# Stick-breaking attention: exp(z) taken from the first pass instead of a second logits matmul, work moved between engines, and one conditioning layer computed later

## The chip, the cores and the metric

One Trainium2 chip, all 8 cores. Each core computes 2 of the 16 sequences and does not talk to the others. The metric is the device time of the slowest core in microseconds, the median of the runs.

## The reference

A trunk of two layers on x (16, 2048, 1024). The conditioning `silu(c) @ ada_w + ada_b` gives a shift, a scale and a gate for each layer. Layer 0 has a pooling mixer and a spatial gating; layer 1 has a chunked gated linear attention and the stick-breaking attention, 8 heads of width 128. Each layer projects its normed input, mixes, multiplies by a SiLU gate, projects back and adds to the residual. The part that the change rewrites is this:

```python
def stick_breaking(q, k, v):
    scale = Dh ** -0.5
    for i in range(S // SB_QBLOCK):
        z = jnp.einsum('bthd,bshd->bhts', q[:, q0:q1], k[:, :q1]) * scale
        strict = np.arange(q1)[None, :] < np.arange(q0, q1)[:, None]
        log_beta = jax.nn.log_sigmoid(z)
        log_1m = jnp.where(strict, jax.nn.log_sigmoid(-z), 0.0)
        after = lax.cumsum(log_1m, axis=3, reverse=True) - log_1m
        w = jnp.where(strict, jnp.exp(log_beta + after), 0.0)
        outs.append(jnp.einsum('bhts,bshd->bthd', w, v[:, :q1]))
```

With L = ln(1 + exp z), the weight is w = exp(z - L - the sum of L over the later keys). That is also exp(z) times exp(-L - that sum).

## The kernel before, in words

The program is written as one list of operations for each engine. A helper class, `Prog`, finds from each operation's `reads` and `writes` which earlier ones it must wait for, and emits one semaphore for each engine. Nothing is reordered: an engine works through its list in the order in which the Python code records it, and an instruction that waits holds up all that stand behind it on its engine. Two conditions are of use here: a write waits for the last write and for all readers of that buffer; and a PSUM bank is a buffer.

A core does both sequences of layer 0 and then both of layer 1, with a barrier between. Each sequence of a layer has five stages: a front end (norm, transpose to `hT`), half 1, an output projection (`outproj`, L527 to L535), half 2, another output projection. `odd_half2` is the second half of layer 1, the stick-breaking attention.

It goes head by head. `step1_pieces` projects q, k and v for a head in 12 pieces, 3 for each block of 512 positions: 8 matmuls of 512 columns for q (L1079) or k (L1089), or 32 of 128 columns for v (L1100), each followed by an evacuation of PSUM bank 7 by VectorE (L1082, L1092, L1103). The pieces of head hh + 1 are strewn into the loop of head hh, one in every third iteration (`every`), before `stA`; the last head has none.

`step2` runs over 40 tiles of a head. A tile is 128 keys by 512 queries (qg is the group of queries, n the tile within the group, jb the block of keys, from the last to the first). The groups have 4, 8, 12 and 16 tiles. The first four tiles of a group lie on the diagonal and have 128, 256, 384 and 512 columns (from `c0` on); n is 0 in the first. The loop is pipelined by hand:

```python
            for m in range(T + 2):
                if 0 <= m - 1 < T: stC(tiles[m - 1])
                if m + 1 < T:      stZ(tiles[m + 1])
                if 0 <= m - 2 < T: stO(tiles[m - 2])
                if pieces and m >= 2 and (m - 2) % every == 0: pieces.pop(0)()
                if m < T:          stA(tiles[m])
                if 0 <= m - 1 < T: stX(tiles[m - 1])
```

`stZ` computes the logits into bank t % 2 (L1128, with the mask L1132 on the diagonal). `stA` takes exp of them into `e_` (L1140, f32, one of three buffers by t % 3) and then L = ln(1 + e) into `L_` (L1142, bf16), and keeps R, the sum of L over the tiles done, in one of two bf16 buffers on GpSimd (L1148, L1153, L1157). `stC` computes z again in bank 2 + t % 2 (L1165), subtracts the triangular sum of L (L1169) and the sum R of the tiles before (L1174), and masks on the diagonal (L1178). `stX` takes exp of that into `w_` (L1189, bf16, t % 2); in a group's first tile GpSimd clears the columns before c0 first (L1187). `stO` accumulates w times v into the output bank (L1197). After a group's last tile it also projects the gate (8 matmuls, L1204), takes its SiLU by three activations (`silu_gate`, L1044 to L1046) and multiplies twice on VectorE (L1209, L1212).

`ada_layer(l)` computes the conditioning of layer l: 6 items, each with two weight loads on GpSimd's queue into the ring `wr` of 6 buffers, 16 matmuls (L390), an add on VectorE, and four small transposes or a copy. Its loads run one item ahead. `prologue` does it for both layers, before the constants (`even_consts`) and the first front end (L467).

Of the kernel before, what the change touches and what calls it, by code (L numbers as in the profile page):

```python
# [9 lines left out]
AF = mybir.ActivationFunctionType  # L10
ALU = mybir.AluOpType
# [202 lines left out]
class MK:  # L214
# [122 lines left out]
    def prologue(self):  # L337
        P, d, NSEQ = self.P, self.d, self.NSEQ
        idf, idb = self.ident_f, self.ident_b
# [3 lines left out]
             reads=['ident_f'], writes=['ident_f'])  # L343
# [24 lines left out]
        gf = self.Gfin  # L368
        fg = d["final_g"]
        P.dma('sp', gf[:], bass.AP(fg.tensor, fg.offset, [[0, 128], [1, D]]), writes=['Gfin'], key='Gfin')  # L370
        for l in range(self.nlayers):
            self.ada_layer(l)

    def ada_layer(self, l):
        P, d, NSEQ = self.P, self.d, self.NSEQ
# [672 lines left out]
    def odd_half2(self, b, hook):  # L1048
# [7 lines left out]
        eb = self.f32[0:3]  # L1056
# [52 lines left out]
        def step2(hh, ws, pieces):  # L1109
# [25 lines left out]
            def stA(tl):  # L1135
                t, n, N, c0 = tl['t'], tl['n'], tl['N'], tl['c0']
                zb = t % 2
                pbZ = banks[zb]
                e_, L_ = eb[t % 3], Lb[t % 3]
                P.op('act', lambda e: e.activation(e_[:, c0:512], pbZ[:, c0:512], AF.Exp), reads=[('psum', zb)],  # L1140
                     writes=[('f32', t % 3)])
                P.op('act', lambda e: e.activation(L_[:, c0:512], e_[:, c0:512], AF.Ln, bias=1.0),  # L1142
                     reads=[('f32', t % 3)], writes=[('b16', t % 3)])
                if n < N - 1:
                    R_ = Rb[t % 2]
                    rk = ('b16', 5 + t % 2)
                    if n == 0:
                        P.op('pool', lambda e: e.tensor_copy(R_[:, c0:512], L_[:, c0:512]), reads=[('b16', t % 3)],  # L1148
                             writes=[rk])
                    else:  # L1150
                        pc0 = tl['prev']['c0']
                        Rp = Rb[(t - 1) % 2]
                        P.op('pool', lambda e: e.tensor_tensor(R_[:, pc0:512], Rp[:, pc0:512], L_[:, pc0:512],  # L1153
                                                               op=ALU.add),
                             reads=[('b16', 5 + (t - 1) % 2), ('b16', t % 3)], writes=[rk])
                        if pc0 > c0:
                            P.op('pool', lambda e: e.tensor_copy(R_[:, c0:pc0], L_[:, c0:pc0]),  # L1157
                                 reads=[('b16', t % 3), rk], writes=[rk])

            def stC(tl):  # L1160
                t, n, c0, qg, jb = tl['t'], tl['n'], tl['c0'], tl['qg'], tl['jb']
                cb = 2 + t % 2
                pbC = banks[cb]
                L_ = Lb[t % 3]
                P.op('pe', lambda e: e.matmul(pbC[:, c0:512], kT[:, jb * 128:(jb + 1) * 128],  # L1165
                                              qT[:, qg * 512 + c0:(qg + 1) * 512], start=True, stop=False),
                     reads=[('kT', p, jb // 4), ('qT', p, qg)], writes=[('psum', cb)])
                last = (n == 0) and (not tl['diag'])
                P.op('pe', lambda e: e.matmul(pbC[:, c0:512], negTri, L_[:, c0:512], start=False, stop=last),  # L1169
                     reads=['negTri', ('b16', t % 3)], writes=[('psum', cb)])  # L1170
                if n >= 1:
                    pc0 = tl['prev']['c0']
                    Rp = Rb[(t - 1) % 2]
                    P.op('pe', lambda e: e.matmul(pbC[:, pc0:512], negOnes, Rp[:, pc0:512], start=False,  # L1174
                                                  stop=(not tl['diag'])),
                         reads=['negOnes', ('b16', 5 + (t - 1) % 2)], writes=[('psum', cb)])
                if tl['diag']:
                    P.op('pe', lambda e: e.matmul(pbC[:, c0:c0 + 128], idb, NEGtri, start=False, stop=True),  # L1178
                         reads=['ident_b', ('NEGm', 0)], writes=[('psum', cb)])

            def stX(tl):
                t, n, c0 = tl['t'], tl['n'], tl['c0']
                cb = 2 + t % 2
                pbC = banks[cb]
                w_ = wb[t % 2]
                if n == 0 and c0 > 0:
                    P.op('pool', lambda e: e.memset(w_[:, 0:c0], 0.0), reads=[('b16', 3 + t % 2)],  # L1187
                         writes=[('b16', 3 + t % 2)])
                P.op('act', lambda e: e.activation(w_[:, c0:512], pbC[:, c0:512], AF.Exp),  # L1189
                     reads=[('psum', cb), ('b16', 3 + t % 2)], writes=[('b16', 3 + t % 2)])  # L1190

            def stO(tl):
                t, n, N, qg, jb, c0 = tl['t'], tl['n'], tl['N'], tl['qg'], tl['jb'], tl['c0']
# [67 lines left out]
    def build(self):  # L1261
# [5 lines left out]
        for b in range(NSEQ):  # L1267
# [2 lines left out]
            st = {}  # L1270
            self.mark('L0 s%d pool' % b)
            self.even_half1(b, lambda: st.update(ow=self.load_ow(d["even_out_w"][0:1024, :])))
            self.mark('L0 s%d out1' % b)
            self.outproj(0, b, st['ow'][0], st['ow'][1], d["x"][b], 'xin', self.xs[b], 'xs', final=False)
            self.mark('L0 s%d sgu' % b)
# [56 lines left out]
```

How the kernel before makes its waits and increments, by code:

```python
        def emit(eng_name, e):  # L166
            for op in self.streams[eng_name]:
                for p in op.waits:
                    if p.dma_key is not None:
                        e.wait_ge(dsem[p.dma_key], 16 * p.dma_n)
                    else:
                        e.wait_ge(esem[p.eng], p.sigcount)
                ins = op.fn(e)
                if op.dma_key is not None:
                    ins.then_inc(dsem[op.dma_key], 16)
                elif op.signaled:
                    ins.then_inc(esem[eng_name], 1)
            if eng_name == 'sp':
                for k, n in final_dma.items():
                    e.wait_ge(dsem[k], 16 * n)
```

## Time and profile before

| | us |
|---|---|
| median of 3 runs (lowest, highest) | 4456.04 (4452.24, 4627.42) |
| the profiled execution | 4454.44 |
| its span, from the first to the last instruction | 4452.7 |
| spans of its 8 cores | 4434.5 to 4452.7 |
| stick-breaking half, sequence 0, about | 2050 to 2810 |
| stick-breaking half, sequence 1, about | 3580 to 4348 |

Busy time of an engine is time in which it executed something. Idle time before an instruction is put down to the event that ended it. TensorE's granted clock is given as a share of full speed, 1.00 being 2.4 GHz and 0.50 being 1.2 GHz. All times are of core 5, the slowest. A duration in a timeline that covers several instructions has their number behind it.

### The profile page before, as it was taken

What the parts mean: (1) busy time and instruction counts of PE and PEld (TensorE: products, weight loads), DVE (VectorE), ACT (ScalarE), POOL (GpSimd) and SP (SyncE); (2) the same over time, 40 slices, a digit from 0 to 9 for tenths busy, and PEclk for the clock granted to TensorE, in tenths of its full rate; (3) what the DMA queues carried; (4) which work ended last, traced back from release to release, by engine and by line L of the source; (5) the groups of instructions that cost most, each with busy time, mean ns of one, the idle gap of its engine ahead of it and who ended that gap; (6) DMA issues with size and microseconds to landing.
All of it is one profiled execution on the core that took longest, in us unless ns stands there. A gap on an engine that the chain in (4) does not pass through costs nothing.

```text
span 4452.7 us, 60261 instructions; the slowest of 8 cores (4434.5 to 4452.7 us)
## 1 busy us (share of the span) xinstructions
PE 3385.7 (76%) x19232; PEld 1870.9 (42%) x19232; DVE 1293.6 (29%) x2479; ACT 1791.7 (40%) x3635; POOL 1077.0 (24%) x1462
## 2 busy tenths in 40 slices
PE   6696795886894877777887777747788787887875
PEld 3443542434443554533443443245555343444432
DVE  1464424454333222233111111442222321111105
ACT  0320311311203333313676667343333156666672
POOL 2140030130211011111443444101111134344440
PEclk8799998998996888889999999978988999899998
DMA  9427125443236021042211110530210513111104
GB/s 138 104 36 177 29 39 166 90 81 109 38 109 142 16 34 15 1 83 88 29 13 17 10 11 1 133 123 1 34 15 1 123 49 39 10 10 11 10 1 142
DMA packets 224738, 253.58 MB, mean 57 GB/s; under 512 B 91008, under 2 KB 174976, under 8 KB 224432
## 3 DMA queue, kind: packets, MB, share of 16 engines
q0 software_dynamic: 176928, 80.26, 16.2%
q1 hardware_dynamic: 47504, 169.48, 11.7%
q8 instruction: 163, 2.67, 0.2%
q14 instruction: 143, 1.17, 0.1%
HBM read 262.85 MB, written 67.11 MB: 74 GB/s over the span
## 4 chain that ended last, share of the span: by engine, by line
PE 49%; ACT 16%; DMA 14%; issue 10%; DVE 7%; POOL 2%; ACTq 0%; DVEq 0%; SPq 0%; POOLq 0%
DMA xs_scratch<-xt 6%; DMA xt<-xs_scratch 4%; PE bank L952 3%; ACT arena L1140 3%; PE bank L1100 3%; PE bank L1079 3%; ACT arena L1142 3%; PE bank L787 3%; DMA xt<-x 3%; PE bank L1204 3%; PE bank L791 3%; PE bank L730 2%; PE bank L1089 2%; PE bank L1169 2%; PE bank L1197 2%
## 5 line engine op out<-in xcount | busy, mean ns | idle before, releaser
L1153 POOL TENSOR_TENSOR arena<-arena 128x512 bf16<-128x512 bf16 (+3 forms) x512 | 500.8, 978 | 664.2 <-ACT arena L1142 531.5
L527 PE MATMUL bank<-ow,yT 128*128 128x512 bf16 x2048 | 488.6, 399 | 123.8 <-DVE tt L532 117.5
L1189 ACT ACTIVATE arena<-bank 128x512 bf16<-128x512 f32 (+3 forms) x640 | 333.8, 522 | 238.8 <-POOL arena L1187 92.6
L1140 ACT ACTIVATE arena<-bank 128x512 f32<-128x512 f32 (+3 forms) x640 | 335.7, 524 | 210.3 <-PE bank L1132 210.3
L1169 PE MATMUL bank<-arena 128*128 128x512 bf16 (+3 forms) x640 | 231.4, 362 | 238.6 <-ACT arena L1142 237.6
L1142 ACT ACTIVATE arena<-arena 128x512 bf16<-128x512 f32 (+3 forms) x640 | 361.9, 565 | 59.1 <-ACT arena L1140 0.4
L527 PEld LDWEIGHTS bank<-ow,yT 128*128 128x128 bf16 x2048 | 203.8, 102 | 407.6 <-issue 203.0
L467 PE MATMUL bank<-diag,xt 128*128 128x128 f32 x1024 | 178.5, 348 | 205.9 <-DVE diag L457 205.9
L1197 PE MATMUL bank<-arena 128*128 128x512 bf16 (+2 forms) x640 | 245.6, 384 | 75.9 <-ACT arena L1189 73.0
L535 DVE TENSOR_TENSOR xt<-tt,xt 128x512 f32<-128x512 f32 x256 | 178.2, 696 | 313.3 <-DMA xt<-xs_scratch 190.8
L467 PEld LDWEIGHTS bank<-diag,xt 128*128 128x128 f32 x1024 | 166.6, 256 | 219.9 <-issue 219.9
L1165 PE MATMUL bank<-arena 128*128 128x512 bf16 (+3 forms) x640 | 234.0, 366 | 0.0
L1169 PEld LDWEIGHTS bank<-arena 128*128 128x128 bf16 x640 | 63.8, 100 | 397.1 <-issue 373.0
L1128 PE MATMUL bank<-arena 128*128 128x512 bf16 (+3 forms) x640 | 229.2, 361 | 0.0
L1174 PE MATMUL bank<-arena 128*128 128x512 bf16 (+3 forms) x576 | 203.9, 354 | 0.0
L1209 DVE TENSOR_TENSOR tt<-bank,sg 128x512 f32<-128x512 f32 x64 | 44.2, 691 | 543.8 <-ACT sg L1046 538.4
L532 DVE TENSOR_TENSOR tt<-bank,Gb 128x512 f32<-128x512 f32 x256 | 175.1, 684 | 10.8 <-PE bank L527 10.6
L990 POOL CAST arena<-arena 128x256 bf16<-128x256 f32 x128 | 50.8, 397 | 460.4 <-DVE arena L987 460.4
L978 PE MATMUL bank<-arena 128*128 128x128 bf16 x256 | 58.1, 243 | 133.8 <-DVE arena L975 133.8
L952 PE MATMUL bank<-wr,hT 128*128 128x256 bf16 x1024 | 159.0, 322 | 0.0
L733 ACT ACTIVATE junk<-bank 128x512 bf16<-128x512 f32 x64 | 38.2, 597 | 294.7 <-PE bank L730 294.7
L1044 ACT ACTIVATE sg<-bank 128x512 f32<-128x512 f32 x128 | 75.8, 592 | 192.6 <-PE bank L1204 152.2
(186 smaller groups left out, 5923.0 us busy)
## 6 DMA issues: line engine op xcount, KB each, us to landing
xt<-xs_scratch SPq DMA_DIRECT2D x128, 512.0 KB, 3.8
xs_scratch<-xt SPq DMA_DIRECT2D x96, 512.0 KB, 4.5
xt<-x SPq DMA_DIRECT2D x64, 512.0 KB, 4.0
wr<-even_in_w POOLq DMA_DIRECT2D x40, 512.0 KB, 8.7
wr<-odd_in_w POOLq DMA_DIRECT2D x80, 256.0 KB, 8.1
out<-xt SPq DMA_DIRECT2D x32, 512.0 KB, 2.6
wr<-ada_w POOLq DMA_DIRECT2D x24, 512.0 KB, 18.9
ow<-even_out_w POOLq DMA_DIRECT2D x8, 1024.0 KB, 15.8
```

What stands on the lines that cost most here:

```text
L467: P.op('pe', lambda e: e.matmul(pb[:, (c % 4) * 128:(c % 4 + 1) * 128], xt[:, c * 128:(c + 1) * 128], diag[:], start=True, stop=True), rea ...
L527: P.op('pe', lambda e, pb=pb, j=j, dh=dh: e.matmul(pb[:, :], yT[:, j, i * 128:(i + 1) * 128], ow[:, j, dh * 512:(dh + 1) * 512], start=(j ...
L952: P.op('pe', lambda e: e.matmul(pbV[:, t2 * 256:(t2 + 1) * 256], hT[:, kc, i * 128:(i + 1) * 128], wv[:, kc, 0:256], start=(kc == 0), stop ...
L1128: P.op('pe', lambda e: e.matmul(pbZ[:, c0:512], kT[:, jb * 128:(jb + 1) * 128], qT[:, qg * 512 + c0:(qg + 1) * 512], start=True, stop=(not ...
L1140: P.op('act', lambda e: e.activation(e_[:, c0:512], pbZ[:, c0:512], AF.Exp), reads=[('psum', zb)], writes=[('f32', t % 3)])
L1142: P.op('act', lambda e: e.activation(L_[:, c0:512], e_[:, c0:512], AF.Ln, bias=1.0), reads=[('f32', t % 3)], writes=[('b16', t % 3)])
L1153: P.op('pool', lambda e: e.tensor_tensor(R_[:, pc0:512], Rp[:, pc0:512], L_[:, pc0:512], op=ALU.add), reads=[('b16', 5 + (t - 1) % 2), ('b ...
L1165: P.op('pe', lambda e: e.matmul(pbC[:, c0:512], kT[:, jb * 128:(jb + 1) * 128], qT[:, qg * 512 + c0:(qg + 1) * 512], start=True, stop=Fals ...
L1169: P.op('pe', lambda e: e.matmul(pbC[:, c0:512], negTri, L_[:, c0:512], start=False, stop=last), reads=['negTri', ('b16', t % 3)], writes=[ ...
L1174: P.op('pe', lambda e: e.matmul(pbC[:, pc0:512], negOnes, Rp[:, pc0:512], start=False, stop=(not tl['diag'])), reads=['negOnes', ('b16', 5 ...
L1189: P.op('act', lambda e: e.activation(w_[:, c0:512], pbC[:, c0:512], AF.Exp), reads=[('psum', cb), ('b16', 3 + t % 2)], writes=[('b16', 3 + ...
L1197: P.op('pe', lambda e: e.matmul(pbO[:, oc0:512], vv[:, jb, :], wb[t % 2][:, oc0:512], start=(n == 0), stop=(n == N - 1)), reads=vkeys(p, j ...
```

## The change

It has four parts. `stC` no longer computes z again and no longer masks: the bank holds only the negative sums. `stX` takes exp of it into an f32 buffer `x_` (two, t % 2, buffers that this half did not use) on ScalarE, and VectorE multiplies it by `e_` into `w_`. The sum R moves from GpSimd to VectorE. And `ada_layer(1)` is recorded after the pooling half of sequence 0, before its output projection, no longer in the prologue.

```diff
--- before.py
+++ after.py
@@ -368,8 +368,7 @@
         gf = self.Gfin
         fg = d["final_g"]
         P.dma('sp', gf[:], bass.AP(fg.tensor, fg.offset, [[0, 128], [1, D]]), writes=['Gfin'], key='Gfin')
-        for l in range(self.nlayers):
-            self.ada_layer(l)
+        self.ada_layer(0)
 
     def ada_layer(self, l):
         P, d, NSEQ = self.P, self.d, self.NSEQ
@@ -1145,49 +1144,43 @@
                     R_ = Rb[t % 2]
                     rk = ('b16', 5 + t % 2)
                     if n == 0:
-                        P.op('pool', lambda e: e.tensor_copy(R_[:, c0:512], L_[:, c0:512]), reads=[('b16', t % 3)],
+                        P.op('dve', lambda e: e.tensor_copy(R_[:, c0:512], L_[:, c0:512]), reads=[('b16', t % 3)],
                              writes=[rk])
                     else:
                         pc0 = tl['prev']['c0']
                         Rp = Rb[(t - 1) % 2]
-                        P.op('pool', lambda e: e.tensor_tensor(R_[:, pc0:512], Rp[:, pc0:512], L_[:, pc0:512],
+                        P.op('dve', lambda e: e.tensor_tensor(R_[:, pc0:512], Rp[:, pc0:512], L_[:, pc0:512],
                                                                op=ALU.add),
                              reads=[('b16', 5 + (t - 1) % 2), ('b16', t % 3)], writes=[rk])
                         if pc0 > c0:
-                            P.op('pool', lambda e: e.tensor_copy(R_[:, c0:pc0], L_[:, c0:pc0]),
+                            P.op('dve', lambda e: e.tensor_copy(R_[:, c0:pc0], L_[:, c0:pc0]),
                                  reads=[('b16', t % 3), rk], writes=[rk])
 
             def stC(tl):
-                t, n, c0, qg, jb = tl['t'], tl['n'], tl['c0'], tl['qg'], tl['jb']
+                t, n, c0 = tl['t'], tl['n'], tl['c0']
                 cb = 2 + t % 2
                 pbC = banks[cb]
                 L_ = Lb[t % 3]
-                P.op('pe', lambda e: e.matmul(pbC[:, c0:512], kT[:, jb * 128:(jb + 1) * 128],
-                                              qT[:, qg * 512 + c0:(qg + 1) * 512], start=True, stop=False),
-                     reads=[('kT', p, jb // 4), ('qT', p, qg)], writes=[('psum', cb)])
-                last = (n == 0) and (not tl['diag'])
-                P.op('pe', lambda e: e.matmul(pbC[:, c0:512], negTri, L_[:, c0:512], start=False, stop=last),
+                P.op('pe', lambda e: e.matmul(pbC[:, c0:512], negTri, L_[:, c0:512], start=True, stop=(n == 0)),
                      reads=['negTri', ('b16', t % 3)], writes=[('psum', cb)])
                 if n >= 1:
                     pc0 = tl['prev']['c0']
                     Rp = Rb[(t - 1) % 2]
-                    P.op('pe', lambda e: e.matmul(pbC[:, pc0:512], negOnes, Rp[:, pc0:512], start=False,
-                                                  stop=(not tl['diag'])),
+                    P.op('pe', lambda e: e.matmul(pbC[:, pc0:512], negOnes, Rp[:, pc0:512], start=False, stop=True),
                          reads=['negOnes', ('b16', 5 + (t - 1) % 2)], writes=[('psum', cb)])
-                if tl['diag']:
-                    P.op('pe', lambda e: e.matmul(pbC[:, c0:c0 + 128], idb, NEGtri, start=False, stop=True),
-                         reads=['ident_b', ('NEGm', 0)], writes=[('psum', cb)])
 
             def stX(tl):
                 t, n, c0 = tl['t'], tl['n'], tl['c0']
                 cb = 2 + t % 2
                 pbC = banks[cb]
-                w_ = wb[t % 2]
+                e_, x_, w_ = eb[t % 3], xx[t % 2], wb[t % 2]
+                P.op('act', lambda e: e.activation(x_[:, c0:512], pbC[:, c0:512], AF.Exp), reads=[('psum', cb)],
+                     writes=[('f32', 3 + t % 2)])
                 if n == 0 and c0 > 0:
                     P.op('pool', lambda e: e.memset(w_[:, 0:c0], 0.0), reads=[('b16', 3 + t % 2)],
                          writes=[('b16', 3 + t % 2)])
-                P.op('act', lambda e: e.activation(w_[:, c0:512], pbC[:, c0:512], AF.Exp),
-                     reads=[('psum', cb), ('b16', 3 + t % 2)], writes=[('b16', 3 + t % 2)])
+                P.op('dve', lambda e: e.tensor_tensor(w_[:, c0:512], e_[:, c0:512], x_[:, c0:512], op=ALU.mult),
+                     reads=[('f32', t % 3), ('f32', 3 + t % 2), ('b16', 3 + t % 2)], writes=[('b16', 3 + t % 2)])
 
             def stO(tl):
                 t, n, N, qg, jb, c0 = tl['t'], tl['n'], tl['N'], tl['qg'], tl['jb'], tl['c0']
@@ -1270,6 +1263,8 @@
             st = {}
             self.mark('L0 s%d pool' % b)
             self.even_half1(b, lambda: st.update(ow=self.load_ow(d["even_out_w"][0:1024, :])))
+            if b == 0 and not one:
+                self.ada_layer(1)
             self.mark('L0 s%d out1' % b)
             self.outproj(0, b, st['ow'][0], st['ow'][1], d["x"][b], 'xin', self.xs[b], 'xs', final=False)
             self.mark('L0 s%d sgu' % b)
```

## Rows read from the trace of the kernel before

**Rows 1.** The page: busy time of each engine; chain that ended last, by engine.

```profile
PE 3385.7 (76%) x19232; PEld 1870.9 (42%) x19232; DVE 1293.6 (29%) x2479; ACT 1791.7 (40%) x3635; POOL 1077.0 (24%) x1462
...
PE 49%; ACT 16%; DMA 14%; issue 10%; DVE 7%; POOL 2%; ACTq 0%; DVEq 0%; SPq 0%; POOLq 0%
```

**Rows 2.** Busy time by stretch, the two stick-breaking halves; then clock, DMA share, GB/s.

```profile
2050.00:2810.00 760.00, 599.49 (x3471) 300.59 (x3469) 104.36 (x153) 524.34 (x1056) 326.62 (x444) 0.92 0.13 14
3580.00:4348.00 768.00, 607.33 (x3514) 305.43 (x3515) 109.77 (x162) 524.37 (x1056) 319.05 (x434) 0.92 0.13 14
```

**Rows 3.** Groups by shape, 2150 to 2750 us, ScalarE: busy, mean ns.

```profile
L1140 ACT ACTIVATE arena<-bank 128x512 f32<-128x512 f32 x174 | 102.6, 589 | 0.0
L1189 ACT ACTIVATE arena<-bank 128x512 bf16<-128x512 f32 x174 | 101.7, 585 | 23.7 <-PE bank L1174 22.2 <-PE bank L1178 1.5
```

**Rows 4.** Waits, 2150 to 2750 us: who waited for whom, total, times, longest.

```profile
ACT sg L1044 <- PE bank L1204: 59.8, 25, 3.3
...
ACT arena L1189 <- PE bank L1178: 39.9, 23, 2.7
ACT arena L1189 <- POOL arena L1187: 37.5, 26, 1.5
...
ACT arena L1189 <- PE bank L1174: 22.2, 54, 0.8
```

**Rows 5.** Timeline, full tiles around one piece: start, duration, instruction, [idle before].

```profile
2420.86 0.59 ACT L1140 ACTIVATE arena<-bank 128x512 f32<-128x512 f32 x1
...
2421.48 1.95 PE L1100 MATMUL bank<-wr,hT 128*128 128x128 bf16 x32
...
2423.53 0.69 DVE L1103 CAST arena<-bank 128x512 bf16<-128x512 f32 x1 [4.81 <-PE bank L1100]
2423.70 0.38 PE L1174 MATMUL bank<-arena 128*128 128x512 bf16 x1
...
2424.17 0.60 ACT L1189 ACTIVATE arena<-bank 128x512 bf16<-128x512 f32 x1 [0.31 <-PE bank L1174]
...
2426.12 0.38 PE L1169 MATMUL bank<-arena 128*128 128x512 bf16 x1 [0.32 <-ACT arena L1142]
...
2426.36 0.59 ACT L1140 ACTIVATE arena<-bank 128x512 f32<-128x512 f32 x1
...
2427.04 0.63 ACT L1142 ACTIVATE arena<-arena 128x512 bf16<-128x512 f32 x1
2427.58 0.58 ACT L1189 ACTIVATE arena<-bank 128x512 bf16<-128x512 f32 x1
...
2428.06 0.59 ACT L1140 ACTIVATE arena<-bank 128x512 f32<-128x512 f32 x1
```

**Rows 6.** Timeline, the end of one group of tiles and the start of the next.

```profile
2466.63 0.60 ACT L1044 ACTIVATE sg<-bank 128x512 f32<-128x512 f32 x1 [2.34 <-PE bank L1204]
...
2469.57 0.69 DVE L1212 TENSOR_TENSOR yT<-bank,tt 128x512 bf16<-128x512 f32 x1
...
2470.89 0.28 ACT L1189 ACTIVATE arena<-bank 128x128 bf16<-128x128 f32 x1 [1.44 <-POOL arena L1187]
...
2471.62 3.49 PE L1089 MATMUL bank<-hT,wr 128*128 128x512 bf16 x8
...
2477.30 0.58 ACT L1189 ACTIVATE arena<-bank 128x512 bf16<-128x512 f32 x1
```

**Rows 7.** Groups of instructions, whole span, VectorE.

```profile
L535 DVE TENSOR_TENSOR xt<-tt,xt 128x512 f32<-128x512 f32 x256 | 178.2, 696 | 313.3 <-DMA xt<-xs_scratch 190.8 <-DMA xt<-x 101.5 <-DVE tt L532 7.7
...
L975 DVE TENSOR_TENSOR arena<-bank,arena 128x128 bf16<-128x128 f32 x128 | 36.5, 285 | 176.5 <-PE bank L972 176.5
```

**Rows 8.** Timeline: conditioning of layer 1, first transposes, loads behind the pooling half.

```profile
65.34 3.41 PE L390 MATMUL bank<-wr,scT 128*2 128x256 bf16 x16
...
119.14 5.67 PE L467 MATMUL bank<-diag,xt 128*128 128x128 f32 x32 [9.30 <-DVE diag L457]
...
329.21 4.42 POOL L149 DMA_DIRECT2D wr<-even_in_w  x5
```

## The prediction

> **What bounds the kernel now.** I read the page first: PE is busy 76% of the span and makes up 49% of the chain that ended last, ACT 16% [rows 1]. A mean like that says nothing of one stage, so I went to the windows. The stick-breaking halves are two stretches of 760 and 768 us, a third of the span, each with PE busy 79%, ACT 69%, DVE 14%, POOL about 42% and a granted clock of 0.92 [rows 2]. Neither PE nor ACT is full, so the waits decide. ACT waits, in the 600 us window, for four things: 25 times for the gate matmuls (59.8 us), 23 and 54 times for the C bank (39.9 and 22.2 us), 26 times for POOL's memset (37.5 us) [rows 4].
>
> The timeline shows the beat. Call a tile's two first activations A and Ln (L1140, L1142), its last X (L1189), its PE group C (L1165 to L1178), its logits Z (L1128), its output matmul O (L1197). With no projection piece near, A, Ln, X start at 0, 0.68, 1.22 us and the next A at 1.69 to 1.70 [rows 5]. That is ACT's own pace: nothing but its queue and the dependence of Ln on A is in it. PE does five full matmuls, one starting every 0.216 us, 1.08 us in all, and sits waiting for Ln. Every third tile a piece of about 1.79 us is in PE's queue (32 matmuls of L1100, or 8 of L1079 or L1089 in 1.73). C of the tile then stands behind it, and X comes 0.31 us late [rows 5]. So three full tiles take 3 x 1.69 + 0.31 = 5.38 us.
>
> **The change, part by part.**
>
> *The logits matmul in C and the mask matmul.* PE loses 0.216 us a full tile. In the beat without a piece that is worth nothing, since PE waits there. Behind a piece it does bring C forward by 0.216, if the piece itself starts when it does now.
>
> *X in f32.* The same 512 columns out of PSUM cost 589 ns into f32 and 585 into bf16 [rows 3]. Nothing.
>
> *The new multiply on DVE.* A tensor_tensor on 512 f32 columns is 0.696 us, and 0.285 on 128 [rows 7], so 0.15 fixed and 1.07 ns a column. It lies between X and O. PE is in order, so C of the tile after next stands behind this O.
>
> *R on DVE.* No row shows a bf16 pair from SBUF on DVE. Its ends are 0.15 (only the fixed part) and 0.70 (as f32). I take 0.42, the fixed part and half of the rest, which is what bytes instead of columns would give, and near the middle of the ends. The Trainium skill ("VectorE: DVE Perf Modes", the perf-mode tier table) gives tensor_tensor on bf16 in SBUF half the f32 time at 2048 elements; no row of this case shows it. POOL is rid of it, but R on POOL held up only the memset, below.
>
> *The beat without a piece, after.* X(m-1) starts at 1.22 and ends at 1.80; R(m), ready at 1.41, is through by 1.83; the multiply runs 1.90 to 2.60; O starts at 2.74 with the hand-over of about 0.14 (L1169 follows Ln's end by 0.15). C(m+1) cannot start before Ln(m+1) ends at 3.00, so at 3.14 [rows 5]. Hidden, with 0.2 to spare. With R at 0.70 about 0.1 is left.
>
> *The beat with a piece.* This is where the sum is made. Take A(0) = 0, and the piece queued in that iteration. O(-2) now starts at 2.74 - 1.69 = 1.05 instead of 0.40, so the piece runs 1.27 to 3.03 (1.76, the mean of its kinds) instead of 0.62 to 2.41. C(0) is two matmuls, at 3.03 and 3.25, done at 3.63; X(0) starts at 3.72, not 2.91: 0.8 late where 0.3 was. DVE's queue holds, in the order of the code, the piece's evacuation, R(0), multiply(-1). The evacuation starts 0.26 behind PE's last matmul [rows 5], at 3.29, and takes 0.69; a following one may start about 0.08 before the end. R(0) runs 3.90 to 4.32, multiply(-1) 4.24 to 4.93. Until then nothing of it could start, though X(-1) ended at 1.80. Two engines wait for it. PE has O(-1) in its queue, at 5.07, with C(1) behind. ACT has A(2): it writes the same e buffer (three of them, t % 3) that multiply(-1) still reads, a reader that the old code did not have. A(2) wanted 3.72 + 0.47 = 4.19 and starts at 5.03. Ln(2) follows at 5.71 and X(1) at 6.25; C(1), done at about 5.9, is in time. A(3) starts at 6.72 instead of 5.38. Three tiles cost **1.34 us more**. Its O(1) starts at 7.76, again 1.05 behind A(3), so the next piece meets the same pattern. With R at 0.70 the two delays grow by 0.1 and 0.3: 1.7. With R at 0.15 it is 1.0.
>
> *The memset.* At a group's start X waits 1.44 us for POOL, whose memset stands behind R [rows 6, 4]. The new X does not touch w, so this wait goes; the multiply takes it over and has long been free of it. But the gate matmuls stand behind O of the group's last tile, which now waits 0.75 more for its multiply, and ACT's silu stands behind them (idle 2.34 now, 3.1 then). So 1.44 - 0.75 = 0.7 gained at each group end without pieces.
>
> *Group ends with a piece on both sides* (tiles 11 and 14, 23 and 26). Walked on from [rows 6]: the piece of tile 11 makes O(11) 1.6 late (X(11) by 0.5, then evacuation and multiply(10), multiply(11)); the silu starts at 2468.2 and not 2466.63; without the memset X(12) comes at 2471.2, where 2470.89 was. Then L1212 and R stand before multiply(12), O(12) and the piece behind it start 1.2 late, at 2472.8, and at this half-rate clock last 3.4. The evacuation, R and multiply(13) end at 2477.9; A(16) waits for that, and X(15) starts at 2479.2 where 2477.30 was: 1.9 late.
>
> *A head's sum.* Pieces lie at iterations 2, 5, ..., 35 of 42 (every third). Six lie in full tiles: 6 x 1.34 = 8.0. Two group ends: 3.8. At the head's start the same walk gives the shorter C at the half clock against the later evacuation, about -0.1. Together +11.7. Seven of eight heads have pieces: 14 x 11.7 = +164. The two last heads gain 3 x 0.7 each: -4. The clock is 0.92, so 16% of 91 us a head runs at half rate; there each dropped matmul is worth 0.43 and PE is nearer the end; I credit 1 us a head beyond the walks: -14. Sum **+146 us**.
>
> *The conditioning of layer 1.* PE gets to it at 65.34, and it is done 9.30 us before the first transposes at 119.14, at 109.84 [rows 8]. Without it they start near 71 (layer 0's gate rows, then the statistics), saving about 48. It now stands between the pooling half and the output projection of sequence 0. POOL reaches its loads at 329.21 [rows 8], 6.5 us before PE is through with the pooling, and they are the same twelve loads, at the pace that held PE before: 45 to 52 us of PE time. What hides elsewhere: the weights of the next half were loaded from there on and still have the 92 us of output projection. I take 0; ends -15 and +15.
>
> The profiled execution was 4454.4 us (span 4452.7), the median of the runs 4456.0, so no correction: 4454 + 146 = **4600 us**.
>
> **Rivals.** *(a) PE is the bound and the relief shows.* For it: 79% busy, and 5 x 3 x 0.216 + 1.79 = 5.03 of the 5.38 us. If multiply(m-1) reached PE in time also near pieces, the memset wait would go (37.5/600 x 1528 = 95 us), half of the C waits (62.1/600 x 1528 / 2 = 79), the gate matmuls would cost 64 x 0.75 = 48 more: 4454 - 126, about 4330 us. Against it: DVE's order of evacuation before multiply. *(b) DVE's latency is partly absorbed.* If PE or ACT catch up so that a piece costs 0.5 and not 1.34, the sum is +146 - 14 x (6 x 0.84 + 2 x 0.8) = +53: 4510 us. For it: small tiles leave slack that I walked only once. *(c) The clock falls.* PE would do 12 x 0.216 + 1.76 = 4.35 us in 6.72, 65%, where it had 93%. Rows only show 0.92 as the stage stands now, and a piece of 3.49 us instead of 1.73 right after a long wait [rows 6]. If two more of twelve pieces run at half rate, each adds 1.7: 14 x 3.4 = 48, at four 96: 4650 to 4700 us. The Trainium skill ("TensorE: Matmul & The Clock Gate", Part 1) says that the gate follows how busy PE has been, which speaks for this one and against the change; [rows 6] agrees, by the piece that takes twice its time after PE had waited. *(d) The move of the conditioning does not cost nothing* but its loads wait: +45 on top, 4645.
>
> **How the numbers follow.** The forecast 0.55, between 4530 and 4670 by R's ends, conditioning's ends and the credit; (a) 0.18; (b) 0.14; (c) 0.10; (d) 0.03. A measurement of this kernel can tell about 2%, 89 us, from no change. (a) lies under 4365; (b) within 4545; the rest above but a small part of the forecast: faster 0.18, same 0.16, slower 0.66. The range leaves out (a) and a little at the top: 4440 to 4720, 4440 since a mixture of (b) with a gain from the conditioning reaches there.
>
> **What would show it.** The two stick-breaking stretches at about 835 us each instead of 760. DVE's multiply waiting for nothing but its own queue behind L1082, L1092, L1103; ACT's A waiting for DVE about 0.8 us once per piece; O waiting for DVE, some 2 us per piece. No X waiting for POOL. The gate's wait 3.1 us instead of 2.34. PE first transposing near 71 us, and the first output projection starting 45 to 50 us later behind the pooling than now. Wrong if DVE's ops near a piece are not in this order, if A never waits for DVE, or if the granted clock in these stretches leaves 0.92 by more than 0.05.

## The result and the profile after

The changed kernel takes 4633.37 us in the median of 10 runs (4617.61 to 4853.05), the kernel before 4481.52 (4452.24 to 4752.22). The ratio is 1.0368, with a 95% interval of 1.0335 to 1.0401: slower by 3.7%. It and all ratios below compare only executions in which neither die had its clock lowered, so they do not equal the quotient of the medians. The profiled execution took 4637.47 us, its slowest core 4635.9, against 4454.44 and 4452.7 before: 183 us more.

The page of the changed kernel, busy times and then the chain that ended last:

```profile
PE 3333.0 (72%) x18073; PEld 1796.0 (39%) x18336; DVE 1855.2 (40%) x3871; ACT 1807.3 (39%) x3635; POOL 509.9 (11%) x710
...
PE 43%; DVE 15%; ACT 14%; DMA 13%; issue 12%; another core or an unknown queue 1%; POOL 1%; DVEq 1%; ACTq 0%; SPq 0%; POOLq 0%
```

PE's busy time fell by 53 us, DVE's rose by 562 and POOL's fell by 567. (18073 matmul records stand against 18336 weight loads, so 263 matmuls are missing from this trace, and a part of PE's fall is theirs.) In the chain DVE went from 7% to 15% and PE from 49% to 43% [rows 1]. The stick-breaking halves, by stretch (busy PE, PEld, DVE, ACT, POOL, then clock, DMA share, GB/s):

```profile
2070.00:2905.00 835.00, 560.10 (x2891) 252.98 (x2942) 381.08 (x834) 525.74 (x1042) 41.62 (x64) 0.91 0.12 14
3665.00:4530.00 865.00, 578.39 (x3071) 264.46 (x3123) 396.93 (x864) 531.93 (x1056) 35.47 (x57) 0.92 0.10 15
```

The lengths of these stretches, 835 and 865 us where [rows 2] has 760 and 768, depend on where they were cut: the first begins 7 us after the half does, the second 21 us before. From the first tile's A to the last tile's the halves take 837.9 and 835.9 us, where they took 746.6 and 750.0 (starts of L1139 and of L1140). That is 177 of the 183 us. ACT does the same work, 526 and 532 us, against 524. What grew is idle time.

Groups by shape in the changed kernel, 2170 to 2770 us (busy, mean ns of one, idle before):

```profile
L1182 DVE TENSOR_TENSOR arena<-arena 128x512 bf16<-128x512 f32 x149 | 102.4, 687 | 8.5 <-ACT arena L1177 8.4
...
L1139 ACT ACTIVATE arena<-bank 128x512 f32<-128x512 f32 x151 | 89.5, 593 | 37.4 <-DVE arena L1182 36.4 <-DVE arena L1152 1.0
L1177 ACT ACTIVATE arena<-bank 128x512 f32<-128x512 f32 x150 | 87.9, 586 | 45.6 <-PE bank L1169 45.0
...
L1152 DVE TENSOR_TENSOR arena<-arena 128x512 bf16<-128x512 bf16 x111 | 46.6, 420 | 30.2 <-ACT arena L1141 27.4 <-ACT arena L1177 2.8
```

The multiply is 687 ns and R 420 ns; X into f32 is 586, where it was 585 into bf16 [rows 3]. The waits, 2170 to 2880 us:

```profile
PE bank L1190 <- DVE arena L1182: 148.9, 187, 1.6
...
ACT arena L1177 <- PE bank L1169: 99.0, 74, 3.4
ACT sg L1043 <- PE bank L1197: 88.3, 26, 4.7
...
ACT arena L1139 <- DVE arena L1182: 45.6, 73, 1.2
```

Two lines are new. PE's O waits 187 times for the multiply, and ACT's A 73 times, by 0.62 us in the mean. The X that waited for POOL [rows 4] is gone. The gate's wait is 88.3 / 26 = 3.4 us (2.4 before). And here is one beat with a piece, to be laid beside [rows 5]:

```profile
2552.29 0.59 ACT L1139 ACTIVATE arena<-bank 128x512 f32<-128x512 f32 x1
...
2553.33 0.38 PE L1190 MATMUL bank<-arena 128*128 128x512 bf16 x1 [0.47 <-DVE arena L1182]
...
2553.55 1.89 PE L1078 MATMUL bank<-hT,wr 128*128 128x512 bf16 x8
...
2555.54 0.69 DVE L1081 TENSOR_SCALAR arena<-bank 128x512 bf16<-128x512 f32 x1 [2.36 <-PE bank L1078]
...
2555.96 0.60 ACT L1177 ACTIVATE arena<-bank 128x512 f32<-128x512 f32 x1 [0.67 <-PE bank L1169]
2556.15 0.41 DVE L1152 TENSOR_TENSOR arena<-arena 128x512 bf16<-128x512 bf16 x1
2556.48 0.68 DVE L1182 TENSOR_TENSOR arena<-arena 128x512 bf16<-128x512 f32 x1
...
2557.26 0.60 ACT L1139 ACTIVATE arena<-bank 128x512 f32<-128x512 f32 x1 [0.70 <-DVE arena L1182]
...
2557.31 0.38 PE L1190 MATMUL bank<-arena 128*128 128x512 bf16 x1 [1.23 <-DVE arena L1182]
...
2558.49 0.58 ACT L1177 ACTIVATE arena<-bank 128x512 f32<-128x512 f32 x1
...
2558.97 0.59 ACT L1139 ACTIVATE arena<-bank 128x512 f32<-128x512 f32 x1
```

From the A at 2552.29 to the one at 2558.97 three tiles pass, 6.68 us, where 5.38 was counted in the kernel before. In between, L1078 is the piece, L1081 its evacuation, L1152 R, L1182 the multiply; A at 2557.26 waited 0.70 for it and O at 2557.31 waited 1.23.

### The profile page after: what moved, and what is told of

Same layout as the page of the kernel before. It is cut to its first block, busy times and chain, and to the rows that moved or that the text cites. A ratio compares the mean times of both kernels' runs of the same rounds, so it can differ in the third digit from the quotient of the medians.

```text
span 4635.9 us, 58991 instructions; the slowest of 8 cores (4583.9 to 4635.9 us)
## 1 busy us (share of the span) xinstructions
PE 3333.0 (72%) x18073; PEld 1796.0 (39%) x18336; DVE 1855.2 (40%) x3871; ACT 1807.3 (39%) x3635; POOL 509.9 (11%) x710
## 3 DMA queue, kind: packets, MB, share of 16 engines
q14 instruction: 155, 1.27, 0.1%
## 4 chain that ended last, share of the span: by engine, by line
PE 43%; DVE 15%; ACT 14%; DMA 13%; issue 12%; another core or an unknown queue 1%; POOL 1%; DVEq 1%; ACTq 0%; SPq 0%; POOLq 0%
DMA xs_scratch<-xt 5%; DVE arena L1182 5%; DMA xt<-xs_scratch 4%; PE bank L951 3%; PE bank L1099 3%; PE bank L1197 3%; PE bank L1190 2%; PE bank L729 2%; PE bank L786 2%; PE bank L1078 2%; ACT arena L1141 2%; PE bank L790 2%; DVE arena L1152 2%; ACT arena L1139 2%; PE bank L650 2%
## 5 line engine op out<-in xcount | busy, mean ns | idle before, releaser
L1139 ACT ACTIVATE arena<-bank 128x512 f32<-128x512 f32 (+3 forms) x640 | 337.1, 527 | 319.7 <-PE bank L1131 210.1
L1177 ACT ACTIVATE arena<-bank 128x512 f32<-128x512 f32 (+3 forms) x640 | 333.2, 521 | 227.2 <-PE bank L1169 225.8
L1182 DVE TENSOR_TENSOR arena<-arena 128x512 bf16<-128x512 f32 (+3 forms) x640 | 388.0, 608 | 35.0 <-ACT arena L1177 33.6
L1164 PE MATMUL bank<-arena 128*128 128x512 bf16 (+3 forms) x596 | 217.1, 364 | 184.4 <-ACT arena L1141 168.5
L1190 PEld LDWEIGHTS bank<-arena 128*128 128x128 bf16 x640 | 62.1, 97 | 605.7 <-issue 604.9
L1152 DVE TENSOR_TENSOR arena<-arena 128x512 bf16<-128x512 bf16 (+3 forms) x512 | 190.5, 372 | 121.7 <-ACT arena L1141 114.1
L1127 PE MATMUL bank<-arena 128*128 128x512 bf16 (+3 forms) x624 | 231.1, 373 | 0.6
L1180 POOL MEMSET arena<- 128x384 bf16 x64 | 26.9, 421 | 1737.2 <-PE bank L1190 1737.2
L1169 PE MATMUL bank<-arena 128*128 128x512 bf16 (+3 forms) x564 | 202.3, 359 | 4.6 <-ACT arena L1177 1.1
L1164 PEld LDWEIGHTS bank<-arena 128*128 128x128 bf16 x640 | 63.2, 99 | 290.0 <-issue 273.7
L1099 PE MATMUL bank<-wr,hT 128*128 128x128 bf16 x2048 | 156.7, 247 | 4.5 <-DVE tt L531 4.5
```

Of the source, the lines that this page charges most:

```text
L1099: P.op('pe', lambda e: e.matmul(pb[:, ti * 128:(ti + 1) * 128], hT[:, kc, i * 128:(i + 1) * 128], wvg[:, kc, 0:128], start=(kc == 0), stop ...
L1127: P.op('pe', lambda e: e.matmul(pbZ[:, c0:512], kT[:, jb * 128:(jb + 1) * 128], qT[:, qg * 512 + c0:(qg + 1) * 512], start=True, stop=(not ...
L1152: P.op('dve', lambda e: e.tensor_tensor(R_[:, pc0:512], Rp[:, pc0:512], L_[:, pc0:512], op=ALU.add), reads=[('b16', 5 + (t - 1) % 2), ('b1 ...
L1177: P.op('act', lambda e: e.activation(x_[:, c0:512], pbC[:, c0:512], AF.Exp), reads=[('psum', cb)], writes=[('f32', 3 + t % 2)])
L1182: P.op('dve', lambda e: e.tensor_tensor(w_[:, c0:512], e_[:, c0:512], x_[:, c0:512], op=ALU.mult), reads=[('f32', t % 3), ('f32', 3 + t % ...
L1190: P.op('pe', lambda e: e.matmul(pbO[:, oc0:512], vv[:, jb, :], wb[t % 2][:, oc0:512], start=(n == 0), stop=(n == N - 1)), reads=vkeys(p, j ...
```

## The experiments

**The conditioning put back.** The changed kernel without its last part:

```diff
-        self.ada_layer(0)
+        for l in range(self.nlayers):
+            self.ada_layer(l)
...
-            if b == 0 and not one:
-                self.ada_layer(1)
```

> The changed kernel with the conditioning of layer 1 back in the prologue; all else as changed. In the traces the first output projection starts at 335.7 us before and at 349.4 after, so the move costs 13.7 us there. If that stays to the end, this kernel takes about 14 us (0.3%) less than the changed one, a ratio to the kernel before of about 1.034. If the loss is absorbed later, it is as the changed one, 1.037. If the move had been the main cost, it would be near 1.00.

Ratio to the kernel before 1.0382 (1.0355 to 1.0410). That overlaps the changed kernel's 1.0368, so the move is worth nothing that shows. The traces say how far one core's profile misleads here. In the changed kernel PE waited 7.88 us for the last weights of layer 0:

```profile
65.22 1.87 PE L389 MATMUL bank<-wr,scT 128*2 128x256 bf16 x8 [7.88 <-DMA wr<-ada_w]
...
75.97 5.97 PE L466 MATMUL bank<-diag,xt 128*128 128x128 f32 x32 [4.13 <-DVE diag L456]
...
349.37 7.04 PE L526 MATMUL bank<-ow,yT 128*128 128x512 bf16 x25 [0.33 <-issue]
```

It started the transposes at 75.97 and the first output projection at 349.4. In two kernels below with the conditioning in the same place (the next one, and the one with R on GpSimd) the projection starts at 326.8 and 333.7; where it is in the prologue, at 335.7 in the kernel before and 334.4 in the one without the second logits matmul. The eight cores of the changed kernel alone start it between 326.3 and 349.4, those of the kernel before between 329.8 and 335.8. So the 13.7 us between the two profiles were scatter of one core; that it comes from the loads is argued from the wait of 7.88 us, not shown.

**The evacuation behind R and the multiply.** Only VectorE's order changes:

```diff
-                if pieces and m >= 2 and (m - 2) % every == 0:
-                    pieces.pop(0)()
                 if m < T:
                     stA(tiles[m])
                 if 0 <= m - 1 < T:
                     stX(tiles[m - 1])
+                if pieces and m >= 2 and (m - 2) % every == 0:
+                    pieces.pop(0)()
```

> The changed kernel with the projection piece recorded behind stA and stX. TensorE's and ScalarE's queues keep their order, since neither function puts anything on TensorE; only on VectorE does the evacuation now stand behind R(m) and multiply(m-1). If the cause is VectorE's order, A never waits for the multiply, and three full tiles with a piece take 5.07 + 0.8 = 5.9 us instead of 6.67: about 0.8 less for each of ten pieces in 14 heads, 90 to 120 us, a ratio of 1.010 to 1.017. If TensorE's clock or the multiply's mere load is the cause, it stays at 1.037.

> The kernel with the piece behind stA and stX once more, since too few of its undisturbed executions were timed. It should be at a ratio of 1.003 to 1.008, by its one profile (4478.5 us).

The first series gave a single comparable time, 4478.51 us; the second a ratio of 1.0080 (1.0059 to 1.0102). So 2.9 of the 3.7% came from one operation's place in VectorE's list. ScalarE's timeline of the first series, X and A around two pieces:

```profile
2486.55 0.60 ACT L1177 ACTIVATE arena<-bank 128x512 f32<-128x512 f32 x1 [0.73 <-PE bank L1169]
2487.04 0.59 ACT L1139 ACTIVATE arena<-bank 128x512 f32<-128x512 f32 x1
...
2492.41 0.60 ACT L1177 ACTIVATE arena<-bank 128x512 f32<-128x512 f32 x1 [0.67 <-PE bank L1169]
2492.91 0.59 ACT L1139 ACTIVATE arena<-bank 128x512 f32<-128x512 f32 x1
```

A no longer waits for DVE behind a piece (over 580 us its waits for the multiply add up to 3.9 us, where they were 45.6 over 710 us). X still waits 0.7 for C, and the beat is 2492.91 - 2487.04 = 5.87 us; 5.9 was expected. The rivals that hang on load or clock are out: VectorE does the same work, and the clock is 0.91 as in the changed kernel.

**Four e buffers.** The buffer that A waits for, taken away as a cause (`stA` and `stX` use `eb[t % 4]`; the room comes from an unused part of NEGm):

```diff
-        eb = self.f32[0:3]
+        eb = self.f32[0:3] + [self.ex]
```

> The changed kernel with four e buffers instead of three, so that A(m) no longer waits for multiply(m-3) to be read out. By my walk A(2) then starts at 4.19 instead of 5.03, but X(1) is held by C(1), which stands behind O(-1): three tiles fall from 6.72 to about 6.45. 0.27 x 10 x 14 = 38 us less, a ratio of about 1.028. If ScalarE's wait for the multiply is the whole loss, it falls by 0.84 x 140 = 118 us, to 1.010.

Ratio 1.0293 (1.0268 to 1.0319); 1.028 was expected. A does not wait for VectorE then, but X waits 0.62 and 0.45 us behind each piece, for a C that stands behind O. The two waits lie beside each other; taking one away gives only what the other leaves, 33 us.

**O one iteration later.** With `stO(tiles[m - 3])`, three w buffers and a loop to T + 3, first alone and then with the evacuation behind R and the multiply as well:

```diff
-                if 0 <= m - 2 < T:
-                    stO(tiles[m - 2])
+                if 0 <= m - 3 < T:
+                    stO(tiles[m - 3])
```

> The changed kernel with stO one iteration later only; the piece and its evacuation stay ahead of R and the multiply on VectorE. TensorE then never waits for the multiply, but ScalarE's A still does. By the walk: piece at 0.63, X(0) 0.2 late, multiply(-1) ends 4.3, A(2) at 4.4 instead of 3.5, three tiles 6.1: between the changed kernel (6.7) and the one with both edits (5.25). With 0.75 us saved at each gate a ratio of 1.005 to 1.015. If TensorE's wait is all that matters, it equals the one with both edits, 0.967.

> The changed kernel with the piece recorded behind stA and stX, and stO one iteration later (tile m-3, three w buffers). Then neither the piece nor C ever stands behind an O that waits for the multiply. The piece starts at 0.63, X(0) is 0.2 late, three tiles take 5.25 (5.38 before the change, 6.7 in the changed kernel), and no X waits for GpSimd. A gain on the kernel before of 14 x (10 x 0.13 + 4 x 1) = 75 to 110 us: a ratio of 0.975 to 0.985. If the price is the clock, or VectorE's load as such, it stays above 1.00.

> The kernel with the piece behind stA and stX and stO one iteration later, once more, for an interval. By the spans of its undisturbed die (4280 to 4303 us) the ratio should be 0.963 to 0.970, lower than the 0.975 to 0.985 first expected.

Alone: 0.9993 (0.9971 to 1.0015), a bit under the expected 1.005 to 1.015. ScalarE's A after two pieces in a row:

```profile
2501.29 0.60 ACT L1141 ACTIVATE arena<-bank 128x512 f32<-128x512 f32 x1 [0.70 <-DVE arena L1184]
...
2507.33 0.60 ACT L1141 ACTIVATE arena<-bank 128x512 f32<-128x512 f32 x1 [0.70 <-DVE arena L1184]
```

2507.33 - 2501.29 = 6.04 us a beat (6.1 expected), and A still waits 0.70 for the multiply. With both edits the ratio is 0.9743 (0.9704 to 0.9782). The first series gave a single comparable time, 4357.91 us; its profile is read on core 0, span 4303.0 us (cores 0 to 3: 4280 to 4303):

```profile
2540.74 0.59 ACT L1141 ACTIVATE arena<-bank 128x512 f32<-128x512 f32 x1
...
2541.37 1.89 PE L1090 MATMUL bank<-hT,wr 128*128 128x512 bf16 x8
...
2543.78 0.60 ACT L1179 ACTIVATE arena<-bank 128x512 f32<-128x512 f32 x1
...
2545.97 0.59 ACT L1141 ACTIVATE arena<-bank 128x512 f32<-128x512 f32 x1
```

A, piece, X, A: 2545.97 - 2540.74 = 5.23 us, 5.25 expected. The clock in 2060 to 2740 us is 0.94 there. The expectation of 0.963 to 0.970, taken from the spans of those four cores, was too bold; the first, 0.975 to 0.985, a little too shy.

Where this kernel gains is not the beat with a piece. From one head's first A to the next head's it takes 86.7 us on core 0, the kernel before 95.7; the six beats with a piece in full tiles are together only 0.4 us shorter (a mean of 5.47 against 5.54). The rest comes at the ends and starts of the groups of tiles, where, for one thing, X no longer waits for GpSimd's memset.

**R on GpSimd again.** In the changed kernel the three operations on R go back to `'pool'`.

> The changed kernel with the running sum R back on GpSimd. VectorE then has evacuation and multiply only, so the multiply behind a piece comes 0.34 us earlier, and so does A: about 0.34 x 10 x 14 = 48 us less, a ratio near 1.027. Against it the memset stands behind R again, now before the multiply of a group's first tile, which can take back some 20 us. If the sum R is what overloads VectorE, it would come back to within 1% of the kernel before.

This was wrong by far. The two comparable times are 4778.89 and 4794.45 us, 7.4 and 7.8% over the 4448.2 that the kernel before took in that series; there is no interval for it. Its groups, 2300 to 2900 us, and two lines of its timeline:

```profile
L1182 DVE TENSOR_TENSOR arena<-arena 128x512 bf16<-128x512 f32 x142 | 149.6, 1075 | 70.2 <-ACT arena L1177 70.2
L1152 POOL TENSOR_TENSOR arena<-arena 128x512 bf16<-128x512 bf16 x107 | 123.2, 1151 | 150.8 <-ACT arena L1141 96.7 <-PE bank L1169 52.4 <-POOL arena L1156 1.1
```

```profile
2544.10 1.15 POOL L1152 TENSOR_TENSOR arena<-arena 128x512 bf16<-128x512 bf16 x1 [2.16 <-ACT arena L1141]
...
2544.49 1.31 DVE L1182 TENSOR_TENSOR arena<-arena 128x512 bf16<-128x512 f32 x1 [1.40 <-ACT arena L1177]
```

The multiply of 512 f32 columns takes 1075 ns in the mean, not 687. The mean hides distinct lengths: 0.68 us where no addition of GpSimd's runs beside it, 1.31 where one started 0.4 us earlier, as here, 1.56 where it started 0.1 us earlier. In the two lines the addition ends at 2545.25 and the multiply at 2545.80. In all 206 cases of the trace where an addition of 512 columns had started first, the multiply ended 0.55 us behind it (546 to 551 ns), whenever it had started itself. To part this from the waits (changed kernel, with this in `stA`):

```diff
+                P.op('pool', lambda e: e.tensor_tensor(self.wx[:, c0:512], L_[:, c0:512], L_[:, c0:512], op=ALU.add),
+                     reads=[('b16', t % 3)], writes=['wx'])
```

> The changed kernel with one more addition per tile on GpSimd, L + L into a scratch buffer that nobody reads. Nothing waits for its result but Ln three tiles later. It is there to see whether GpSimd's work beside VectorE lengthens VectorE's. With R on GpSimd the multiply of 512 columns took 1075 ns in the mean and not 687. If that is the two engines sharing a way to the buffer, the multiply is again above 1000 ns here and the kernel 100 to 250 us slower than the changed one, 1.06 to 1.09. If it was due to waits, the multiply stays at 690 and the time at 1.037.

Ratio 1.0765 (1.0743 to 1.0787). R stays on VectorE here and nobody reads what GpSimd adds, but still:

```profile
L1144 POOL TENSOR_TENSOR arena<-arena 128x512 bf16<-128x512 bf16 x119 | 132.9, 1117 | 181.7 <-ACT arena L1142 179.5 <-ACT arena L1180 2.2
L1185 DVE TENSOR_TENSOR arena<-arena 128x512 bf16<-128x512 f32 x116 | 109.0, 940 | 3.6 <-ACT arena L1180 3.6
```

940 ns in the mean. It falls a little short of the 1000 expected, since part of the additions miss the multiply. Its timeline has both cases:

```profile
2499.81 0.43 DVE L1155 TENSOR_TENSOR arena<-arena 128x512 bf16<-128x512 bf16 x1 [0.70 <-ACT arena L1142]
2499.84 1.29 POOL L1144 TENSOR_TENSOR arena<-arena 128x512 bf16<-128x512 bf16 x1 [2.94 <-ACT arena L1142]
2500.23 1.46 DVE L1185 TENSOR_TENSOR arena<-arena 128x512 bf16<-128x512 f32 x1
...
2503.35 1.04 POOL L1144 TENSOR_TENSOR arena<-arena 128x512 bf16<-128x512 bf16 x1 [0.73 <-ACT arena L1142]
...
2505.04 0.69 DVE L1185 TENSOR_TENSOR arena<-arena 128x512 bf16<-128x512 f32 x1
```

With no such operation of the other engine beside it the addition takes 1.04 us and the multiply 0.69. Where R on VectorE (L1155) starts just ahead of the addition, the addition takes 1.29; the multiply behind it then takes 1.46 and ends 0.56 us after it. So an operation of either engine that reads two operands from SBUF holds up one of the other's: the one that starts second ends late. The Trainium skill ("VectorE: DVE Perf Modes", "Two Vector instructions with no wait between them") has a second SBUF read interface that GpSimd and a VectorE instruction with two SBUF inputs share; that fits, and the runs show its size here: 0.6 to 0.9 us on a multiply of 0.69 that it meets, 0.25 us on an addition of 1.04. The kernel before is spared: VectorE reads PSUM in these stretches, and such operations (L1082, L1092, L1103) take 0.69 us in it, as their like do in the two kernels with the additions on GpSimd.

**What the removed matmul was worth.** In the kernel before, L1165 and L1178 are taken out and nothing is put in:

```diff
-                P.op('pe', lambda e: e.matmul(pbC[:, c0:512], kT[:, jb * 128:(jb + 1) * 128],
-                                              qT[:, qg * 512 + c0:(qg + 1) * 512], start=True, stop=False),
```

> The kernel before without the second logits matmul and the mask in C, and with nothing in their place: the factor exp(z) is left out of the weights. It prices what the change removes. By my beats it is worth about 0.2 us for each piece and a little at the half clock: 20 to 50 us, a ratio of 0.989 to 0.996. If TensorE is the bound in these stretches, 8.6 us a head at full clock go, 16 x 8.6 = 137 us, a ratio near 0.97.

Ratio 0.9939 (0.9918 to 0.9959), 27 us. That is all that 640 matmuls with their masks bring here. (The kernel leaves out the factor exp(z), so it is a price and not a candidate.) The granted clock fell too, 0.89 where it was 0.92 [rows 2], in a stretch within the same half:

```profile
2120.00:2700.00 580.00, 434.34 (x2399) 219.35 (x2440) 83.69 (x123) 404.15 (x811) 252.17 (x338) 0.89 0.14 15
```

**The memset ahead of R.** The kernel before with one edit, which is no part of the change (the same lines are taken out of `stX`):

```diff
+                if n == 0 and c0 > 0:
+                    w_ = wb[t % 2]
+                    P.op('pool', lambda e: e.memset(w_[:, 0:c0], 0.0), reads=[('b16', 3 + t % 2)],
+                         writes=[('b16', 3 + t % 2)])
                 if n < N - 1:
                     R_ = Rb[t % 2]
```

> The kernel before with one edit: the memset of w in a group's first tile is recorded in stA ahead of R, so GpSimd does it before it waits for Ln. The 1.44 us wait at each of 64 group starts should go: 64 x 1.44 = 92 us, a ratio of 0.979, if nothing else is late there. If C or the piece behind O then sets the pace, half of it: 0.990. It tells how much of the gain of the mended order is this wait and how much the second logits matmul.

> The kernel before with only the memset recorded ahead of R, once more, for an interval. By its first profile (4308.7 us, spans 4270 to 4309) the ratio should be 0.966 to 0.974: the 92 us of the wait itself and some 50 us more from pieces that start earlier and from a clock of 0.91 instead of 0.89. If that first profile was a chance, the ratio is 0.979 to 0.990 as first expected.

The first series gave 4310.99 and 4308.66 us; the second gives a ratio of 0.9708 (0.9685 to 0.9732). Ln and the X behind it, in a group's first tile:

```profile
2445.68 0.42 ACT L1142 ACTIVATE arena<-arena 128x256 bf16<-128x256 f32 x1
2446.01 0.26 ACT L1190 ACTIVATE arena<-bank 128x128 bf16<-128x128 f32 x1
```

X starts 0.33 us after Ln does, where it waited 1.44 [rows 6]. The 64 waits are 92 us; 4454 x 0.0292 = 130 us came. The starts of A say where: in the two halves together 128 us went (683.2 and 685.7 us from the first A to the last, core 3), 64 x 1.55 = 99 of it between the second and the third A of each group, where the wait stood. The beats with a piece kept their length (5.49 us in the mean, 5.54 before). The clock of the second series' profile, 2120 to 2700 us, is 0.97:

```profile
2120.00:2700.00 580.00, 474.67 (x2927) 246.47 (x2926) 87.30 (x127) 434.53 (x883) 269.67 (x368) 0.97 0.14 16
```

Most of the remaining 29 us lie between tiles 3 and 5, 9 and 10, and 15 and 16 of a head. That they come from the clock and from pieces that start earlier is argued from this row, not shown by a run. This kernel has the lowest ratio of all and beats both the kernel before and the changed one. Its interval overlaps that of the changed kernel with its order mended (0.9704 to 0.9782), so between those two nothing is decided.

## Why the prediction was right

The forecast was +146 us, 4600; the profiled execution came out at +183 and the ratio at +164. The sign, the mechanism and the stretch were right; the sum is short by 18 to 37 us, by two terms below.

*The beat with a piece* stood as walked. From A(0) = 2552.29: O(-2) at 1.04 (walked 1.05), the piece at 1.26 (1.27), its evacuation at 3.25 (3.29), X(0) at 3.67 (3.72), R(0) at 3.86 (3.90), multiply(-1) at 4.19 (4.24), A(2) at 4.97 (5.03), O(-1) at 5.02 (5.07), X(1) at 6.20 (6.25), A(3) at 6.68 (6.72). The four experiments that took away the evacuation's place, the buffer and O's place, one at a time and two together, gave beats of 5.87, about 6.4, 6.04 and 5.23 us, where the same walk had 5.9, 6.45, 6.1 and 5.25. Over the 14 heads with pieces the six beats of a head in full tiles take 6.88 us in the mean, where they took 5.54: +1.34 (5.38 and 6.72 were walked, so the difference is right and both ends are 0.16 higher).

*R at 0.42 us*: 0.420 measured. The Trainium skill's half of the f32 time for a bf16 tensor_tensor in SBUF ("VectorE: DVE Perf Modes", the perf-mode tier table), which it gives at 2048 elements, would make an estimate of 0.34 us from the 0.687 here; the trace is above that by about half of the fixed 0.15 us.

*X in f32 and the multiply* cost what was said: 0.586 and 0.687 us.

*Group ends with a piece on both sides*: ACT's line of the second one in a head, counted from the A of tile 23 at 2558.97. The one before to compare is that of tile 11 in [rows 6], with a piece on both sides as well; the first line is its A, of the kernel before, and the others are of the changed kernel:

```profile
2460.54 0.59 ACT L1140 ACTIVATE arena<-bank 128x512 f32<-128x512 f32 x1
...
2566.55 0.60 ACT L1043 ACTIVATE sg<-bank 128x512 f32<-128x512 f32 x1 [3.32 <-PE bank L1197]
...
2569.28 0.26 ACT L1177 ACTIVATE arena<-bank 128x128 f32<-128x128 f32 x1
...
2577.97 0.58 ACT L1177 ACTIVATE arena<-bank 128x512 f32<-128x512 f32 x1
```

The silu comes 7.58 us after that A (6.09 before, so +1.5; walked +1.6), and the X of the group's fourth tile 19.00 after it (16.76): +2.24, where +1.9 was walked. X(12)'s counterpart at 2569.28 waits for nobody. In the mean of 14 heads the two group ends (A(11) to A(16), A(23) to A(28)) are 1.7 and 2.1 us longer.

*The head's sum* is one of the two terms that were mis-sized. From one head's first A to the next head's, the mean of the 14 heads with pieces is 108.8 us, where it was 95.7 (all eight cores: 108.6 to 108.9, and 95.4 to 95.9). That is +13.1; +11.7 was forecast. 14 x 1.4 = 20 us. The starts of A say where it lies. Six beats with a piece in full tiles give +8.0, as walked, and the two group ends +3.8, as walked. The rest is the start of the head, from the A of tile 39 to the A of tile 7 of the next head: +1.2, where the walk had -0.1. In that stretch the first group of four tiles ends with a piece behind it, and the prediction names no group end there. The last head of each half, without pieces, went from 78.7 to 75.4: -3.3, where -2.1 was forecast.

*The credit for the half clock*, 14 us, is the other term. It did not come: the clock in the stretch is 0.91 to 0.92, where it was 0.92, and the mean head came out longer than walked. The experiment that removes the matmul alone shows 0.89, so the relief may in part be taken back by the clock; no run separates this.

*The conditioning at 0* was right within what can be seen: the first transposes start at 75.97 and not at 119.14, and the ratio with the conditioning put back is the same within 0.3%.

*The rivals.* (a), PE as the bound, priced the removed matmuls and waits at 126 us. PE's share was never more than 27, by the removal alone. The wait for the memset was worth more than its 95 us, but the change swapped it for longer ones at the gate and behind each piece: at the third and fourth groups of a head the A of the third tile comes 1.55 us sooner after that of the second, and the A behind the gate 1.5 us later. (b) wanted 0.5 us a piece, and 1.34 were measured. (c) is not seen: the clock was 0.91 and 0.92, where it was 0.92. (d) was nothing that shows.

## What to carry to other kernels

When work moves to an engine that looks idle (14% here), write down that engine's list around it: what it stands behind, and who waits for it. Here an evacuation that waits 2 us for TensorE stood ahead of a 0.69 us multiply, and this order cost 2.9%; with the evacuation behind it and its reader one iteration later the same multiply left the kernel 2.6% faster than before. That gain came at the ends and starts of groups, not in the beat with a piece, and the kernel before with only its memset moved is 2.9% faster; so no run shows that the change itself is worth keeping. A new reader of a buffer is a new wait of its next writer, even when nothing new is computed late. And price what is removed on the beat that holds, not on the engine's sum: 640 matmuls were worth 0.6%, and one memset in front of a wait 2.9%.

## What the runs showed of the hardware that was not expected

A VectorE tensor_tensor on two f32 operands in SBUF takes 0.68 us alone and mostly 1.31 to 1.56 when an addition of two bf16 operands in SBUF is under way on GpSimd as it starts; it ends 0.55 us behind that addition, early or late as it may have started. GpSimd's addition keeps its 1.15 us where it came first (1151 ns in the mean, 1152 before). Where VectorE's R came first, in the kernel with the added load, the addition went from 1.04 to 1.29. A mean over both cases (1075, 940, 1117 ns) shows neither. Had GpSimd kept R, as it seemed cheap to do, the change would have cost over 7% and not 3.7.

The granted clock of the stick-breaking stretches moved with how well PE was fed: 0.97 with the memset ahead, 0.94 with O later, 0.92 before, 0.91 changed, 0.89 with the matmul taken out, 0.88 in a like stretch with the added load on GpSimd. The wait taken away gave 130 us for its 92, and the matmuls taken away 27 us for some 138 (640 x 0.216). Most of the latter PE had spent while ScalarE set the beat; how much of either is the clock, no run separates.
